# Gates and sum of the retention on GpSimd, and one early out-projection part ahead of the last tile's score-value products

**Profiler page.** The page is one execution under the profiler, slowest core; times in us unless marked ns, Lnnn a source line. Parts: engine busy times, 40 slices in busy tenths (PEclk is TensorE's granted clock), DMA queues, the critical chain, the costliest instruction groups (busy, mean ns, idle before and its releaser), DMA issues.

```text
span 2084.1 us, 36401 instructions
## 1 busy us (share of the span) xinstructions
PE 1951.4 (94%) x14936; PEld 1087.7 (52%) x14936; DVE 538.4 (26%) x1213; ACT 450.2 (22%) x947; POOL 145.6 (7%) x122
## 2 busy tenths in 40 slices
PE   4999999996999999999989999989699999999997
PEld 3756677873443434343365657778544343434342
DVE  1166124533111111111131932253511111111013
ACT  3131233231111112121132223232221121212112
POOL 0000001000101010101000000100010101111110
PEclk8999999997999999999999999999799999999998
DMA  8313122347999999999924122215559999999996
GB/s 311 101 46 118 45 77 84 143 154 276 388 389 390 393 390 393 390 393 386 401 99 138 41 92 71 81 55 202 219 203 392 390 393 388 394 385 397 385 396 240
DMA packets 172887, 532.98 MB, mean 256 GB/s; under 512 B 17296, under 2 KB 50192, under 8 KB 172560
## 3 DMA queue, kind: packets, MB, share of 16 engines
q1 hardware_dynamic: 155248, 493.53, 61.5%
q0 software_dynamic: 11712, 22.29, 4.9%
q10 hardware_dynamic: 5856, 16.16, 2.0%
HBM read 506.59 MB, written 25.33 MB: 255 GB/s over the span
## 4 chain that ended last, share of the span: by engine, by line
PE 67%; DMA 15%; SPq 8%; DVE 4%; issue 4%; ACT 1%; DVEq 0%; ACTq 0%
PE wide L1230 12%; DMA ring<-w_up 12%; PE wide L829 9%; PE wide L819 8%; SPq L636 7%; PE wide L1110 7%; PE wide L1238 7%; PE narrow L1261 6%; PE wide L1274 3%; DMA ring<-w_down 2%; PE turned L778 2%; PE narrow L750 1%; PE wide L946 1%; DMA ring<-w_mod 1%; PE narrow L1133 1%
## 5 line engine op out<-in xcount | busy, mean ns | idle before, releaser
L1230 PE MATMUL wide<-ring,ht 128*64 128x512 f32 x2048 | 454.6, 599 | 9.7 <-DMA ring<-w_up 5.0
L1230 PEld LDWEIGHTS wide<-ring,ht 128*64 128x64 f32 x2048 | 143.8, 138 | 305.1 <-issue 277.7
L1261 PE MATMUL narrow<-ring,ht 128*64 128x512 f32 x1024 | 234.3, 599 | 2.2 <-DMA ring<-w_down 2.2
L1238 PE MATMUL wide<-ring,ht 128*32 128x256 f32 x4096 | 234.3, 381 | 0.0
L2163 DVE TENSOR_TENSOR ht<-ht,wide 128x512 f32<-128x512 f32 x64 | 35.5, 555 | 680.4 <-ACT ht L1731 460.0
L829 PE MATMUL wide<-stream,ht 128*128 128x256 f32 (+1 forms) x960 | 195.4, 366 | 3.5 <-DVE ht L1832 3.5
L829 PEld LDWEIGHTS wide<-stream,ht 128*128 128x128 f32 x960 | 171.8, 193 | 25.7 <-issue 5.0
L1238 PEld LDWEIGHTS wide<-ring,ht 128*32 128x32 f32 x4096 | 126.8, 110 | 108.0 <-issue 31.3
L819 PE MATMUL wide<-ht,stream 128*128 128x128 f32 (+1 forms) x640 | 176.5, 438 | 0.0
L1731 ACT ACTIVATE ht<-wide 128x512 f32<-128x512 f32 x32 | 19.1, 597 | 623.5 <-PE wide L1230 623.5
L2343 POOL DMA_INDIRECT moe_sums<-ht x60 | 93.3, 1555 | 713.6 <-DVE ht L2180 638.9
(11 more groups left out here) (277 smaller groups left out, 1545.8 us busy)
## 6 DMA issues: line engine op xcount, KB each, us to landing
ring<-w_gate SPq DMA_DIRECT2D x256, 512.0 KB, 12.4
ring<-w_up SPq DMA_DIRECT2D x256, 512.0 KB, 14.2
ring<-w_down SPq DMA_DIRECT2D x128, 1024.0 KB, 20.0
stream<-w_mod SPq DMA_DIRECT2D x38, 1024.0 KB, 5.5
stream<-w_in SPq DMA_DIRECT2D x20, 1024.0 KB, 7.2
ring<-w_mod SPq DMA_DIRECT2D x10, 1024.0 KB, 19.0
stream<-w_out SPq DMA_DIRECT2D x6, 1024.0 KB, 7.1
moe_sums<-x ACTq DMA_DIRECT2D x10, 512.0 KB, 4.7
```

The source lines that it names most:

```text
L1230: ins = mm(psW[h * 64:(h + 1) * 64, 0, w * HALFW:(w + 1) * HALFW], xT[:, k, 0:CAPS], ring[:, k, w, h * HALFW:(h + 1) * HALFW], start=(k == ...
L1238: ins = mm(psW[q * STRIP:(q + 1) * STRIP, 1, w * QW:(w + 1) * QW], xT[:, k, CAPS:SLOTS], ring[:, k, w, q * QW:(q + 1) * QW], start=(k == 0 ...
L1261: ins = mm(psN[c * 64:(c + 1) * 64, 0, :], hmT[:, j, h_ * 64:(h_ + 1) * 64], ring[:, KD + k // 2, k % 2, c * HALFW:(c + 1) * HALFW], start ...
```

**Starting point.**

| what | value |
|---|---|
| time, median of 3 runs | 2093.74 us (2089.33 to 2096.74) |
| profiled execution | 2086.26 us, its span 2084.1 us |
| TensorE busy | 1951.4 us (94%) |
| VectorE busy | 538.4 us (26%) |
| ScalarE busy | 450.2 us (22%) |
| GpSimd busy | 145.6 us (7%) |
| TensorE line L1110 (out-projection) | 480 matmuls, 115.0 us |
| GpSimd between 350 and 424 us | nothing |
| granted TensorE clock, 365.0 to 374.2 us | 1.00 |
| granted TensorE clock, 374.2 to 379.6 us | 0.81 |
| granted TensorE clock, 379.6 to 389.7 us | 0.76 |
| granted TensorE clock, 389.7 to 400.0 us | 1.00 |

**Computes.**

```python
def head_group_norm(o, g):
    mu = jnp.mean(of, axis=-1, keepdims=True)
    var = jnp.mean(jnp.square(of - mu), axis=-1, keepdims=True)
    y = ((of - mu) * lax.rsqrt(var + EPS)).astype(o.dtype)
    return y.reshape(o.shape[0], o.shape[1], -1) * g
...
    scores = jnp.einsum('bcihd,bcjhd->bchij', qc, kc) * intra
    inner = jnp.einsum('bchij,bcjhe->bcihe', scores, vc)
...
    cross = jnp.einsum('bcihd,cbhde,hi->bcihe', qc, s_prev, q_dec)
    return (inner + cross).reshape(bsz, n, h, -1), s_fin
...
    y = jax.nn.silu(gate_f) * head_group_norm(o_f, gn_g) + jax.nn.silu(gate_b) * head_group_norm(o_b[:, ::-1], gn_g)
...
    x = x + g1 * (jnp.concatenate([y_a, y_b, y_c, y_d], axis=-1) @ lw['w_out'])
    ...
    x = x + g2 * expert_choice_ffn(h2, lw['router'], lw['w_gate'], lw['w_up'], lw['w_down'])
```

**Patch.** Per tile, VectorE stops after the scaling with the reciprocal deviation; GpSimd does the two gate multiplies and the sum. VectorE waits for all five sums before it writes the router's weights (they lie over the gates). On TensorE the first of the three early parts of latent tile 0 moves ahead of the last tile's score-value products; the other two stay behind them.

```diff
--- before.py
+++ after.py
@@ -324,7 +324,7 @@
 
 
 
-DVE_LINKS = 147
+DVE_LINKS = 137
 
 
 def build(nc, io):
@@ -522,6 +522,7 @@
         s_tab, s_msk = sem("decay_tables"), sem("masks_ready")
         s_kdk, s_qtd, s_sret = sem("k_decayed"), sem("q_decayed"), sem("states_ready")
         s_ocen, s_osq, s_ovar, s_ostd, s_yc = sem("ret_centred"), sem("ret_squares"), sem("ret_var"), sem("ret_std"), sem("ret_out")
+        s_oscaled, s_gated = sem("ret_scaled"), sem("ret_gated")
         s_res, s_st_out = sem("residual_added"), sem("state_stored")
         s_lexp, s_aff = sem("logit_exp"), sem("affinity_ready")
         s_out_half, s_out3, s_routed, s_tile_lg = sem("out_half_done"), sem("out3_landed"), sem("router_scaled"), sem("tile_logits_done")
@@ -1092,9 +1093,11 @@
                     if t + 1 < NT:
                         ret_scores(t + 1)
                     ret_cross(t)
+                    if t == NT - 1:
+                        W.claim(pe, l, "o.0")
+                        out_part(l, 0, 0, OTHERS)
                     ret_inner(t)
-                W.claim(pe, l, "o.0")
-                for u in range(NSTREAM):
+                for u in range(1, NSTREAM):
                     out_part(l, 0, u, OTHERS)
                 pe.wait_ge(s_yc, (l + 1) * NT)
                 turn_rows(l, "yc", yct)
@@ -2035,12 +2038,7 @@
 
                 dve.wait_ge(s_ostd, l * NT + t + 1)
                 link(V.reciprocal(rrstd[:, t, :], rdev[:, t, :]))
-                link(V.tensor_tensor(heads(t), heads(t), rrstd[:, t, :].unsqueeze(2).broadcast_to([P, 8, NOPE]), ALU.mult))
-                o = otok[:, t, :].rearrange("p (f d c e) -> p f d c e", f=2, d=2, c=NG)
-                for d in range(2):
-                    ins = V.tensor_tensor(o[:, :, d], o[:, :, d], gates[:, d, t, :].rearrange("p (c f e) -> p f c e", c=NG, f=2), ALU.mult)
-                link(ins)
-                V.tensor_tensor(yct[:, t, :].rearrange("p (c f e) -> p f c e", c=NG, f=2), o[:, :, 0], o[:, :, 1], ALU.add).then_inc(s_yc, 1)
+                V.tensor_tensor(heads(t), heads(t), rrstd[:, t, :].unsqueeze(2).broadcast_to([P, 8, NOPE]), ALU.mult).then_inc(s_oscaled, 1)
 
             def retention(l):
                 masked_scores(l, 0)
@@ -2253,6 +2251,7 @@
                     elif kind == "out":
                         N.taken(dve, l, "modc.4")
                         scales(l, A2, modT[:, 4 * KD:5 * KD, :], par("n2g"))
+                        dve.wait_ge(s_yc, NT * l + NT)
                         route_weights(l)
                         for j in ("g1.s", "g1.p"):
                             W.taken(dve, l, j)
@@ -2331,6 +2330,16 @@
                     Q.tensor_tensor(kdk[:, d].rearrange("p t (h n) -> p t h n", h=HEADS), ktok.rearrange("p t (h n) -> p t h n", h=HEADS),
                                     kd[:, d * HEADS:(d + 1) * HEADS].unsqueeze(1).unsqueeze(3).broadcast_to([P, NT, HEADS, NOPE]), ALU.mult).then_inc(s_kdk, 1)
 
+                for j in ("rgf.s", "rgf.p", "rgb.s", "rgb.p"):
+                    W.taken(pool, l, j)
+                for t in range(NT):
+                    pool.wait_ge(s_oscaled, l * NT + t + 1)
+                    o = otok[:, t, :].rearrange("p (f d c e) -> p f d c e", f=2, d=2, c=NG)
+                    for d in range(2):
+                        Q.tensor_tensor(o[:, :, d], o[:, :, d], gates[:, d, t, :].rearrange("p (c f e) -> p f c e", c=NG, f=2), ALU.mult).then_inc(s_gated, 1)
+                    pool.wait_ge(s_gated, 2 * NT * l + 2 * t + 2)
+                    Q.tensor_tensor(yct[:, t, :].rearrange("p (c f e) -> p f c e", c=NG, f=2), o[:, :, 0], o[:, :, 1], ALU.add).then_inc(s_yc, 1)
+
                 N.wait(pool, l, "lg.s")
                 settle(pool)
                 Q.memset(xT[:, :, GROWS:SLOTS], 0.0)
```

**After the run.** Change in run time: +0.39%.

The changed kernel takes 2097.74 us (median of 9 runs, 2094.32 to 2102.26) against 2090.25 us of the kernel before on the same chip (9 runs). The ratio is 1.0039, 95% interval [1.0026, 1.0051]: slower by some 8.2 us (5.4 to 10.7). The profiled execution's span is 2095.8 us.

A forecast was written before the change was run, and what follows sets the result against it. The prediction took VectorE and TensorE, finishing together at each layer's retention end, as the joint bound. A turning 1.2 us earlier less 0.5 to 1.5 us was netted as 0 to 1 us gained per layer: 2093 us, range 2086 to 2100.

The forecast's parts named there:

- TensorE would be ready for the turning at 12.9 us instead of 17.6: End of each layer's retention: score-value products take 2.00 us instead of 2.90, two out-projection parts 5.6 us; ready about 385.1, not 389.8.
- VectorE's shortened chain would end at 13.0 us: End of retention: last tile's output no earlier (about 380.0), scaled tiles 2, 3 and 4 at about 382.8, 384.3 and 385.2.
- GpSimd would end at 16.2 us: Gates and sums: 0.5 to 0.65 us an operation, 1.9 us a tile, ending about 388.4; turning some 1.2 us earlier per layer.
- The slow stretch behind the wait: TensorE idles some 3.3 us just before the turning; slow running then moves onto the path, costing 0.5 to 1.5 us.
- The sum: Earlier turning less slow running behind the wait: net about 0 to 1 us gained in each of two layers.
- The way to slower that the prediction named: GpSimd at 1 us an operation ends about 392, slow clock follows: 5 us a layer, 2104 us; chance 0.12 for slower by over 0.3%.
- the strongest rival: Follow-up rival at the retention's end: GpSimd simply slower than VectorE, TensorE order irrelevant; changed kernel's ratio 1.004; no chance given.

**Why the prediction was wrong.**

The prediction was no change to speak of, a gain of 0 to 1 us in each of two layers: the turning of the retention rows would start 1.2 us sooner, and a slow stretch of TensorE behind its wait would cost 0.5 to 1.5 us. Measured was a loss of 0.39% (interval 0.26% to 0.51%), about 8 us. **The main cause is the TensorE clock: the change puts 5.75 us of idle time right in front of the turning of the retention rows, the granted clock falls from 1.00 to 0.50 there, and the turning and the 12 matmuls behind it, which nothing hides, take 2.96 us more in the first layer and 3.02 us in the second.** With 24 matmuls of no use put into that wait, and nothing else altered, the turning started just as late, the clock stayed at 1.00 and the kernel took 2088.63 us, a ratio of 0.9999 [0.9987, 1.0011] to the kernel before.

Point by point, with times counted from the start of the score-value products of tile 3, the last but one of five:

- *TensorE would be ready for the turning at 12.9 us instead of 17.6.* Right, it was ready at 12.3 us: the last tile's products went from 2.90 to 1.90 us, and the two early parts of the out-projection behind them took 5.40 us.
- *VectorE's shortened chain would end at 13.0 us, held up by the last tile's later output.* Right to the tenth: 13.0 us. The early part that now stands ahead of the last tile's products delays that output, and VectorE idled 1.56 us for it.
- *GpSimd would end at 16.2 us, so that the turning starts 1.2 us sooner.* This term failed, by 1.8 us in the first layer and 1.5 us in the second. GpSimd ended at 17.9 us and the turning started 0.59 us later than before (0.26 us in the second layer). An operation took 0.70 to 0.73 us and not 0.5 to 0.65: scaled down from an operation of 1280 elements (2343 ns, 1.8 ns an element) the estimate came out low; these take 2.7 ns or more an element. The third tile, beside VectorE's scalings, took 3.0 us instead of 2.1.
- *The slow stretch behind the wait costs 0.5 to 1.5 us a layer.* This is the step that failed most. The mechanism was right, but its size was guessed below what the trace of the kernel before showed: there the products behind an idle time of 2.50 us took 0.9 us longer, and the three parts behind them about 2 us, 2.9 us together. On the path it cost 0.73 us in the turning and 2.23 us in the next 12 matmuls, 2.96 us together.

The sum was loose too: 1.2 less 0.5 to 1.5 is between 0.7 us gained and 0.3 us lost, not 0 to 1 us gained, and with the 2.9 us of that trace it would have been a loss of 1.7 us a layer. It took both misses to make the measured loss: by an estimate from these numbers the first layer would have lost 1.8 us instead of 3.55 us with the turning's start as forecast and the slow stretch as measured, and 1.6 us with the slow stretch at the forecast's middle and the start as measured. The way to slower that the prediction named, GpSimd at 1 us an operation beside a busy VectorE and the slow clock behind it, 5 us a layer, had the right causes and too much of the first: only the third tile took about 1 us an operation (1.94 us for two, 1.05 us for one), and GpSimd ended at 17.9 us and not at 19.8. That the measured 2097.74 us lies inside the forecast 2086 to 2100 us is luck: that range was set around 2093.74 us, the median of 3 runs of the kernel before, and 9 runs gave 2090.25 us.

In the kernel before, the cost was there as well, but hidden: TensorE lost its time in the three early parts while VectorE was still gating, and both were done within half a microsecond of each other (VectorE at 389.37 us, TensorE at 389.84 us). The change freed TensorE of that first idle time and gave it a longer one right before the turning, where no other engine's work hides the slow stretch that follows.

Each half of the change does this by itself. With the TensorE order changed alone, and gates and sum still on VectorE, the kernel took 2095.63 us (ratio 1.0034 [1.0020, 1.0048]): the turning started 0.16 us sooner than before, behind 4.99 us of idle time, and the 12 matmuls took 5.41 us. With GpSimd's part alone it took 2094.85 us (1.0017 [1.0001, 1.0033], only just clear of no change): the turning started 0.34 us sooner, behind 2.40 us of idle time, and the 12 matmuls took 5.46 us. So the slowness of GpSimd, the strongest rival, isn't needed for the loss; in the changed kernel it accounts for the later start, 0.85 us in both layers together.

The Trainium skill, "TensorE: Matmul & The Clock Gate", section "What's actually happening", says that TensorE's clock is gated at 1.2 or 2.4 GHz by "how busy the PE has been recently". The trace agrees: granted 1.00 up to the wait, 0.50 in the turning behind it, and 1.00 in the same place when the wait is filled.

Open: of the 8.2 us (5.4 to 10.7) the retention stages of the two layers explain 6.8 us. The span of the one profiled execution is longer by 11.7 us. Part of the rest lies in slow-clock stretches elsewhere, such as 1040 to 1060 us (granted 0.74 there; 1.00 from 1040 to 1056 us in the kernel before). In the one profiled execution of each, the matmuls near 1050 us were as slow with either half alone, and at full speed with the wait filled; whether the change has a part in such stretches was not tried.

**What to carry to other kernels.**

Moving work from a busy engine to a free one, or a filler forward to close a gap, only pays if the join behind it (the point where one engine needs the other's last result) comes sooner by more than a slow stretch behind a new wait costs. Here each half alone brought the turning forward, by 0.34 and 0.16 us in the first layer, and the kernel was slower: TensorE's idle time landed right in front of the join, and the slow clock that followed fell on work that nothing hid. So count what an idle time costs by the slow rows behind one in the trace, and ask for every gap what runs beside the slow stretch. Where the wait can't be shortened, keep TensorE busy up to the join: 24 spare matmuls there brought the ratio from 1.0039 to 0.9999, which undoes the loss and gains nothing over the kernel before.

**What the runs showed of the hardware.**

With GpSimd's part alone, TensorE idled 2.40 us before the turning; the turning's first 8 matmuls still took 1.07 us, and then the clock was at half (granted 0.50) for the next 12 matmuls (5.46 us against 2.83). In the changed kernel the idle time was 5.75 us; the turning already ran at 0.50, and the 12 matmuls took 5.05 us. The two don't compare idle times alone: with GpSimd's part alone the clock had been at 0.88 on average over the 14.7 us before the wait, in which TensorE had idled once for 1.24 us; in the changed kernel it had been at 1.00. Waits of 0.52 us were followed by full speed (2.83 us for 12 matmuls).

Elementwise operations of 256 f32 elements took GpSimd 0.70 to 0.73 us, against 0.38 to 0.43 us on VectorE.

GpSimd and VectorE were slower where GpSimd's gates and VectorE's scaling, both on SBUF, ran side by side: a pair of multiplies 1.94 against 1.41 us, a sum 1.05 against 0.72 us, and one of two scalings 0.98 against 0.69 us (the other still took 0.69 us). Beside VectorE's masking, which reads one of its inputs from PSUM, neither was: the pair from 373.15 us and the masking from 372.99 us took 1.41 us each, as elsewhere. The Trainium skill, "SBUF — State Buffer", section "Who interferes with whom", has the rule: a VectorE instruction with two SBUF inputs contends with a GpSimd instruction that reads SBUF. The trace agrees, as the scaling has two SBUF inputs and the masking has one.
